# Squares of the gated projection's value blocks: added on DVE, then one block summed over the partitions by TensorE

**Trace summary.** One profiled execution on the slowest core, in us unless ns is written; L12 is line 12 of the kernel. 1 busy time (PEld: TensorE's weight loads), 2 busy tenths in 40 slices (PEclk: granted clock), 3 DMA queues, 4 the chain that ended last, 5 costly groups with the idle time before them and its releaser, 6 DMA issues.

```text
span 2099.7 us, 38261 instructions
## 1 busy us (share of the span) xinstructions
PE 2042.7 (97%) x16494; PEld 1991.9 (95%) x16508; DVE 1429.4 (68%) x2205; ACT 1042.3 (50%) x1626; POOL 149.2 (7%) x230
## 2 busy tenths in 40 slices
PE   8999999999999999999999999879999999999999
PEld 7999899999998999999999998669999999999999
DVE  5787558887735688887777778746666555555554
ACT  5554455455645544554454445544445444555443
POOL 0005001110000011101101110300000000000000
PEclk9999999999999999999999999999999999999999
DMA  6441158884532588868868884235774555343553
GB/s 249 158 144 61 52 207 305 302 300 171 202 120 102 213 314 304 300 224 314 306 249 304 304 306 160 101 121 199 256 256 163 194 186 184 142 158 142 184 186 132
DMA packets 74388, 434.40 MB, mean 207 GB/s; under 512 B 8419, under 2 KB 8435, under 8 KB 34156
## 3 DMA queue, kind: packets, MB, share of 16 engines
q1 hardware_dynamic: 46460, 329.69, 43.1%
q0 software_dynamic: 27472, 100.69, 14.4%
q10 hardware_dynamic: 288, 1.57, 0.2%
HBM read 430.86 MB, written 1.06 MB: 206 GB/s over the span
## 4 chain that ended last, share of the span: by engine, by line
PE 88%; DVE 8%; ACT 2%; DMA 1%; issue 1%; SPq 0%; ACTq 0%; DVEq 0%
PE WRK L525 58%; PE ACC L525 28%; DVE low L1910 2%; DMA raw<-in_weights 1%; DVE AR L1932 1%; DVE PROJ L2074 1%; DVE XL L1927 1%; ACT high L1277 1%; DVE MRING L1981 0%; ACT AR L1776 0%; ACT AR L1679 0%; DVE X L1967 0%; DVE SIDE L2179 0%; DVE AR L2177 0%; ACT RINV L1303 0%
## 5 line engine op out<-in xcount | busy, mean ns | idle before, releaser
L525 PE MATMUL WRK<-XH,high 128*128 128x256 f32 x3312 | 954.6, 288 | 27.6 <-DVE XL L1927 26.8
L525 PE MATMUL WRK<-XL,high 128*128 128x256 f32 x3312 | 944.9, 285 | 0.0
L525 PE MATMUL WRK<-XH,low 128*128 128x256 f32 x3312 | 944.7, 285 | 0.0
L1910 DVE TENSOR_TENSOR low<-raw,high 128x1024 fp32r<-128x1024 f32 x618 | 732.9, 1227 | 266.8 <-ACT high L1277 266.3
L1277 ACT ACTIVATE high<-raw 128x1024 fp32r<-128x1024 f32 x618 | 617.9, 1048 | 256.7 <-DMA raw<-in_weights 162.6
L525 PEld LDWEIGHTS WRK<-XH,high 128*128 128x128 f32 x3312 | 643.9, 194 | 37.6 <-issue 25.9
L525 PEld LDWEIGHTS WRK<-XL,high 128*128 128x128 f32 x3312 | 644.2, 194 | 1.5 <-issue 1.2
L525 PEld LDWEIGHTS WRK<-XH,low 128*128 128x128 f32 x3312 | 643.7, 194 | 0.0
L525 PE MATMUL ACC<-HIDH,high 128*128 128x256 f32 x1232 | 351.0, 285 | 1.1 <-DVE HIDL L1995 1.1
L525 PE MATMUL ACC<-HIDH,low 128*128 128x256 f32 x1232 | 348.6, 283 | 0.0
L525 PE MATMUL ACC<-HIDL,high 128*128 128x256 f32 x1232 | 348.6, 283 | 0.0
(11 more groups left out here) (312 smaller groups left out, 1706.5 us busy)
## 6 DMA issues: line engine op xcount, KB each, us to landing
raw<-in_weights SPq DMA_DIRECT2D x309, 1024.0 KB, 4.9
MRING<-in_wmod POOLq DMA_DIRECT2D x184, 512.0 KB, 5.2
cst<-in_cst SPq DMA_DIRECT2D x1, 1536.0 KB, 17.7
PROJ<-bias_line POOLq DMA_DIRECT2D x1, 1536.0 KB, 8.1
SIDE<-in_mem SPq DMA_DIRECT2D x4, 256.0 KB, 3.9
X<-in_x SPq DMA_DIRECT2D x1, 1024.0 KB, 12.6
SIDE<-in_mem POOLq DMA_DIRECT2D x1, 1024.0 KB, 5.3
SIDE<-in_ctx ACTq DMA_DIRECT2D x1, 1024.0 KB, 8.3
```

The lines of the kernel that those rows point to most:

```text
L525: return te.matmul(out, lhsT, rhs, start=start, stop=stop, **kw)
L1910: last = ve.tensor_tensor(m.low[:, n % RAW, cols], m.raw[:, n % RAW, cols], m.high[:, n % HIGH, cols].bitcast(F32), ALU.subtract)
```

**Old kernel.**

- median of three runs: 2097.53 us (2094.34 to 2103.11)
- profiled execution: 2100.97 us, span 2099.7 us
- PE (TensorE) busy: 2042.7 us, 97% of the span
- DVE busy: 1429.4 us, 68%
- ACT (ScalarE) busy: 1042.3 us, 50%
- chain that ended last: PE 88%, DVE 8%, ACT 2%, DMA 1%, issue 1%

**Reference program.**

```python
def rms_norm_2(x, g):
    xf = x.astype(jnp.float32)
    y = xf * lax.rsqrt(jnp.mean(xf * xf, axis=-1, keepdims=True) + EPS)
    return (y * g.astype(jnp.float32)).astype(x.dtype)

def mixer_c(h, w_in, v_g, w_sp, b_sp, w_out):
    b, n = h.shape[:2]
    z = jax.nn.gelu(h @ w_in)
    u, v = jnp.split(z, 2, axis=-1)
    v = rms_norm_2(v, v_g)
    vc = v.reshape(b, n // CHUNK, CHUNK, GMLP_GROUPS, GMLP_GROUP_DIM)
    sv = jnp.einsum('gpq,bnqgc->bnpgc', w_sp, vc) + b_sp.T[None, None, :, :, None]
    return (u * sv.reshape(b, n, GMLP_WIDTH)) @ w_out
```

**Patch.** DVE adds the eight blocks of squares: at the third, fourth and fifth slot it adds two blocks to the first two, and then the first two to each other. TensorE waits for that and does one matmul for each half of the tokens.

```diff
+        self.v_added = new("v_squares_added")
...
         def turn_values():
             for a in range(TT2):
                 tok = slice(a * P, (a + 1) * P)
-                for k in range(DK):
-                    if a == 0 and k % 2 == 0:
-                        te.wait_ge(s.v_squared, k // 2 + 1)
-                    last = mm(m.WRK[:, 3, a:a + 1], m.squares[:, k, tok], ones[:, 0:1], k == 0, k == DK - 1)
+                te.wait_ge(s.v_added, 1)
+                last = mm(m.WRK[:, 3, a:a + 1], m.squares[:, 0, tok], ones[:, 0:1])
             last.then_inc(s.v_summed, 1)
...
                 last.then_inc(s.v_scaled, 1)
+            if 2 <= u <= 4:
+                ve.wait_ge(s.v_squared, u)
+                ve.wait_ge(*own.now())
+                ve.tensor_tensor(m.squares[:, 0:2, :], m.squares[:, 0:2, :], m.squares[:, 2 * u - 2:2 * u, :], ALU.add
+                                 ).then_inc(*own.up())
+            if u == 4:
+                ve.wait_ge(*own.now())
+                ve.tensor_tensor(m.squares[:, 0, :], m.squares[:, 0, :], m.squares[:, 1, :], ALU.add).then_inc(s.v_added, 1)
             if u == 5:
                 ve.wait_ge(s.loaded["bsp"], 16)
```

**Effect.** New time over old: 0.9973, so close to no change.

The kernel takes 2094.05 us (median of 12 runs, 2089.54 to 2099.11) against 2099.57 us before (12 runs, 2094.34 to 2103.11). The ratio is 0.9973, with a 95% interval of 0.9963 to 0.9984: 5.5 us less, between 3.4 and 7.8 us. The prediction gave 2094.7 us and a saving of 2.9 us. The time lies in the range, but the saving lies outside the interval, so a term is probably missing.

The account below looks back on a forecast made before the run. The prediction took TensorE to bound the kernel where the change acts: 3.2 us of pieces removed, less a wait of some 0.3 us, leaves 2.9 us, so 2097.5 - 2.9 = 2094.6 us; it predicted 2094.7 us, range 2090.0 to 2100.0 us.

Parts of the forecast that it names:

- within 0.5%: Whole kernel: the outcome that its time changes by no more than 0.5% either way, given a chance of 0.93.
- TensorE bounds the place, and the sum stands in its way with nothing to hide it: Between the fifth slot's last tile and the transposes: waits are TensorE's alone, so all 3.2 us removed lie on the path.
- A piece costs 0.113 us, 28 of them 3.2 us: Sum over partitions on TensorE: 32 traced pieces, two per matmul, become four, so 28 x 0.113 = 3.2 us go.
- DVE's adds fit beside the low parts, and TensorE waits some 0.3 us for the last: DVE before the sum: last add done at 1847.25 us, TensorE wants it at 1847.04 us, a wait of some 0.3 us.
- The sixth slot covers ScalarE's root, copies and rounding: Behind the sum: 5.75 us of TensorE matmuls cover ScalarE's work, which begins about 2 us earlier; the chain stays TensorE's.
- What is left is 2.9 us: Net saving at the sum, pieces removed less TensorE's wait for DVE: 2.9 us, which should reach the kernel's end.
- The other explanation: Rival posed after the measurement: the changed program, wherever its instructions and semaphores lie, brings about 2.6 us; no chance given.
- The strongest way to slower: DVE's last adds: ScalarE's rounding holds the low part another 3 to 5 us, about 2099 us; slower by over 0.5%: 0.03.

**Why the prediction was right, and where a term was missing.**

The kernel became 5.5 us faster (3.4 to 7.8 us) where 2.9 us were forecast. The time lay in the forecast range, and "within 0.5%" was right, but the range of 2090.0 to 2100.0 us also holds the 2099.57 us of the kernel before, so that is a weak test. That 2094.7 us were forecast and 2094.05 us measured is luck: the forecast started from 2097.53 us, the median of three runs, 2.0 us under the median of twelve, and this nearly cancels the 2.6 us by which its saving was too small. The main cause is that TensorE does fourteen one-column matmuls less on the path, 28 pieces in the trace, which shows each as two. They cost twice: by their own time, 3.13 us in the traces (2.86 us with the wait for DVE), and by a lower clock behind them, 1.6 to 1.7 us wherever it fell, as it did in four traces of five.

- **TensorE bounds the place, and the sum stands in its way with nothing to hide it: right.** With TensorE's cut alone, and no adds, the time from ScalarE's gelu of the fifth slot to that of the sixth, each of which waits for TensorE, fell from 11.03 to 7.90 us, and the kernel took 2096.17 us against 2100.84 us of the kernel before, timed again beside it.
- **A piece costs 0.113 us, 28 of them 3.2 us: right for the pieces themselves.** The 11.03 - 7.90 = 3.13 us show it. A piece moves one column and costs nearly what one of 256 columns does (one about every 0.12 us). That is why summing more blocks over the partitions is dear, however narrow the result. The Trainium skill (TensorE: Matmul & The Clock Gate, LDWEIGHTS (loading the stationary operand)) says that a weight load costs by the columns of the stationary operand, columns / 1.2 in ns; by an estimate from it the 128 columns here take 107 ns. The 113 ns measured at full clock are near that, which fits a piece that is mostly weight load; at half clock a piece took about 0.21 us, and there the measured figure decides.
- **DVE's adds fit beside the low parts, and TensorE waits some 0.3 us for the last: right.** They took 0.68, 0.68, 0.68 and 0.42 us, and TensorE waited 0.21 us, which the forecast's own times gave too before it rounded up. With the adds and the wait kept and all sixteen matmuls put back, the kernel took 2102.68 us against 2100.84 us, a ratio of 1.0006 (0.9993 to 1.0019): the adds bring nothing by themselves.
- **The sixth slot covers ScalarE's root, copies and rounding, so nothing is given back behind the place: right in the traces, with little to spare.** The next slot took 9.32 us from gelu to gelu in both kernels. But ScalarE's wait for TensorE ahead of the sixth gelu fell from 1.25 to 0.41 us, as its root now starts at the end of its table load. By an estimate from that wait, a further cut of more than 0.4 us of TensorE's work here would have had to wait for ScalarE.
- **"What is left is 2.9 us" was the step that failed: the clock behind the sum stood in it at nothing.** The forecast read a trace in which the clock stayed at 1.00 there. In the traces of five executions with the sixteen-matmul sum in its place, one each of five kernels, it fell in four: the transposes behind it took 3.19, 2.42, 3.24 and 3.45 us, and 1.94 us only in the trace that the forecast rested on. With two matmuls it did not fall in either of two traces (1.95 and 1.94 us). With the long sum put in at 27 further places the clock fell behind all 27, and with the short one behind none; the two kernels took 2290.83 and 2158.61 us, 4.90 us for each place, of which 3.16 us are the pieces and 1.7 us the clock. In the gated projection itself a fall cost 1.6 us from gelu to gelu.
- **The sum with that term** is 2.9 us and, at four executions in five, 0.8 x 1.7 = 1.4 us: 4.3 us, or 4.6 us if it falls each time. Both lie inside 3.4 to 7.8 us. The 1 us up to the median of 5.5 us is less than the measurement tells apart, and no run here assigns it. The four in five rest on five traces only.
- **The mean granted clock on record for every execution points the same way.** Over the twelve executions after the change it was 0.9877, over 29 of the kernel before 0.9860. By an estimate that splits each span into span times clock and the remainder, the kernel after has 3.3 us less at full clock and loses 3.5 us less to a lower one, each with a standard error of about 1 us; with TensorE's cut alone it is 2.7 and 1.7 us. This can't fix the term of 1.7 us: the half-clock stretches elsewhere scatter too. By the same split the kernel before, in its two groups of executions, and the kernels with only the semaphore or only the adds lose 27.6 to 31.2 us, which differ by 3.6 us though all have the long sum.
- **The other explanation, that the changed program brings the rest wherever it acts, found nothing in what was tested.** With the semaphore alone added the kernel took 2101.64 us against 2100.84 us, a ratio of 1.0004 (0.9993 to 1.0016), and with DVE's adds the 2102.68 us above. What TensorE's shorter program does to the instructions behind it, apart from the work removed, no run tests by itself.
- **The strongest way to slower, adds that come 3 to 5 us late, did not occur.** ScalarE's rounding came in time, and DVE waited 0.40 us for it ahead of the low part.

The profiled pair alone would have misled: its spans differ by 7.9 us, of which 5.4 us arose ahead of the change, where the two kernels do the same work. In 1400 to 1500 us the mean granted clock was 0.93 in one and 0.98 in the other.

**What to carry to other kernels.**

A sum over partitions as one-column matmuls costs two pieces of 0.113 us for each block and half of the tokens here, nearly as much as two pieces of full width: add the blocks on an engine with idle time first, and check when its last add ends against when TensorE wants it. Where a stretch of narrow matmuls stands among wide ones, look at the granted clock behind it in several traces, since one trace may show none of its price. Compare a forecast saving with a saving and not a time with a time: a base from three runs can hide a missing term. To price something that happens once per execution and depends on chance, put it in many times in both forms and divide. That gives the price; how often it is paid in the original place has to be read there (four traces of five, against 27 places of 27).

**What the runs showed of the hardware that was not expected.**

- TensorE's clock fell with the engine busy throughout. Behind 3.63 us of one-column matmuls the mean granted clock was 0.52 over 3.5 us, with PE busy for 3.50 of the 3.50 us. With the sum done nine times it was 0.50 (1.2 GHz) for 53 us, at PE busy 53.00 of 53.00 us, and 1.00 (2.4 GHz) again in the slot behind. The Trainium skill (TensorE: Matmul & The Clock Gate, HAM oscillation — how this bites in real kernels) warns of gaps in which TensorE is idle; here the trace has no such gap and the clock still fell, so the busy share alone does not tell.
- Whether it falls at a given place differs between executions: of the same sixteen matmuls in the same place one trace shows the transposes behind them at 1.94 us and another at 3.19 us. The same page (What's actually happening) says that how many matmuls run slow varies from run to run, and these traces agree.
- In the window at the lower clock a one-column piece cost 53.00 / 251 = 0.21 us, against 0.113 us at the full clock: such a piece took nearly twice as long at half the clock.
